# The first expert of a routed layer multiplied raw in column tiles, with the branch ahead of it

## The edit

The counts are made and the branch taken before the first expert. In the branch with the mixed item the first expert (at most 32 rows, exactly one expert over 128) is no longer split: each half is multiplied raw in float32, its four contraction blocks in four column tiles of 32 columns each, so that one bank holds four partial sums; ScalarE copies the bank, and TensorE adds the four parts by products with `fold_t`, four identities of 32 stacked. Its slots come free when TensorE is done with a half. The down products put two contraction blocks of each output half into column tiles, and the scatter adds them. The three narrow experts that remain are unrolled instead of looped over. The other branch keeps the old first item and the loop.

```diff
+NARROWS = NE - 2 - SMALLS
+COPY_AFTER = {AT[(kind, j, 1)]: (kind, j) for kind in "GU" for j in range(FT)}
+FOLD_AFTER = {AT[("U", j, 1)] + 2: j for j in range(FT)}
+NEXT_GATHER_AFTER = {AT[("U", 4, 0)] - 2: 0, AT[("U", 5, 0)] - 2: 1}
+FIRST_GATES_AFTER = AT[("G", 6, 0)]
...
             sp.wait_ge(items_ready, 1)
-            narrow = sp.value_load(counts_i[0:1, 0:1], min_val=MIN_NARROW, max_val=MAX_NARROW)
             wide = sp.value_load(counts_i[0:1, 1:2], min_val=0, max_val=1)
...
             with sp.If(wide > 0):
+                for n in range(RAW_SLOTS, NH):
+                    sp.wait_ge(unit_done, n - RAW_SLOTS + 1)
+                    half(0, *HALVES[n], n % RAW_SLOTS)
+                sp.wait_ge(items_ready, 2)
+                for i in range(NARROWS):
+                    e = sp.value_load(order_i[0:1, i + 1:i + 2], min_val=0, max_val=NE - 1)
+                    for n in range(NH):
+                        if i == 0 and n < RAW_SLOTS:
+                            sp.wait_ge(unit_done, NH - RAW_SLOTS + n + 1)
+                        else:
+                            sp.wait_ge(lo_ready, i * NH + (n - RAW_SLOTS + 1))
+                        half(e, *HALVES[n], n % RAW_SLOTS)
...
+                link(v.scalar_tensor_tensor(there, lone, 1.0, there, ALU.is_equal, ALU.mult))
+                link(v.tensor_tensor(there, there, begins, ALU.mult))
+                v.tensor_copy(counts_i[:, 1:2], there).then_inc(items_ready, 1)
...
-            LISTS = {2: gates, 4: counted, 7: chosen, 9: placed_rows, 11: row_masks, 13: item_table, 15: item_order}
-
+            LISTS = {9: placed_rows, 11: row_masks, 13: item_table, 15: item_order}
+
+            gates()
+            counted()
+            chosen()
...
+            def first_product(n):
+
+                kind, j, h = HALVES[n]
+                s = n % RAW_SLOTS
+                w = ring[:, s * HW:(s + 1) * HW]
+                pe.wait_ge(raw_in[s], (n // RAW_SLOTS + 1) * 16)
+                if kind == "D":
+                    if h == 0:
+                        pe.wait_ge(trio_h, j + 1)
+                    for c in range(2):
+                        for s2 in range(2):
+                            t = 32 * (c + 2 * s2)
+                            ins = mm(psum[4 + s2][t:t + 32, :], h0[:, j % 2, 2 * h + c, :],
+                                     w[:, c * D + s2 * 512:c * D + s2 * 512 + 512], start=j == 0 and h == 0, stop=j == FT - 1 and h == 1)
+                else:
+                    if n < 2:
+                        pe.wait_ge(picks_copied, n + 1)
+                    bank = psum[(0 if kind == "G" else 2) + j % 2]
+                    for k in range(4):
+                        ins = mm(bank[32 * k:32 * k + 32, :], x0[:, 4 * h + k, :], w[:, k * 512:(k + 1) * 512], start=h == 0, stop=h == 1)
+                ins.then_inc(unit_done, 1)
+
+            def first_fold(j):
+
+                pe.wait_ge(trio_x, 2 * j + 2)
+                if j == 0:
+                    pe.wait_ge(picks_made, 1)
+                if j:
+                    pe.wait_ge(trio_h, j)
+                for g in range(2):
+                    for k in range(4):
+                        o = j % 2 * T + g * P + k * TINY
+                        ins = mm(psum[6][:, o:o + TINY], ug0[:, j % 2, g, k * P:(k + 1) * P], fold_t[:, :], start=True, stop=True)
+                ins.then_inc(trio_t, 1)
...
+            def first_item():
+
+                for n in range(NH):
+                    first_product(n)
+                    if n in FOLD_AFTER:
+                        first_fold(FOLD_AFTER[n])
+                    if n in NEXT_GATHER_AFTER:
+                        g = NEXT_GATHER_AFTER[n]
+                        if g:
+                            pe.wait_ge(xl_ready, 1)
+                        gather(2 * TB, g)
+                    if n == FIRST_GATES_AFTER:
+                        pe.wait_ge(picks_made, FIRST_MADE)
+                        pe.wait_ge(xl_ready, 2)
+                        for tb in range(TB):
+                            ins = nc.tensor.transpose(psum[7][:, tb * P:(tb + 1) * P], gat0[:, tb, :, :].rearrange("p g c -> p (g c)"), ident[:, :])
+                        ins.then_inc(picks_used, 1)
...
+            pe.wait_ge(items_ready, 1)
+            wide = pe.value_load(counts_i[0:1, 1:2], min_val=0, max_val=1)
             with pe.If(wide > 0):
-                mixed_item(narrow)
+                first_item()
+                for i in range(NARROWS):
+                    narrow_item(i, i - 1 if i else None, 1)
+                mixed_item(NARROWS)
             with pe.Else():
-                last_combine(narrow)
+                narrow_item(0)
...
```

More of the change, by code:

```diff
@@ L159 @@
 SMALLS = 3
-MIN_NARROW, MAX_NARROW = NE - 1 - SMALLS, NE + 3
+MAX_NARROW = NE + 3
 MAX_ROWS = NE + 4
@@ L666, in final_gain @@
                 sp.dma_start(fin_g[:, :], final_g.rearrange("(a n) -> a n", a=1).broadcast_to([P, D])).then_inc(fg_in, 16)
[L668 to L676, removed]
+            for n in range(RAW_SLOTS):
+                if n < 2 * EARLY_SLOTS and n % 2 == 0:
+                    m = len(STREAM) - EARLY_SLOTS + n // 2
+                    name, count = consumed(m)
+                    sp.wait_ge(CONSUMED[name], count)
+                half(0, *HALVES[n], n)
@@ L697, in _ @@
                 final_gain()
             with sp.Else():
+                for n in range(RAW_SLOTS, NH):
+                    sp.wait_ge(lo_ready, n - RAW_SLOTS + 1)
+                    half(0, *HALVES[n], n % RAW_SLOTS)
+                sp.wait_ge(items_ready, 2)
+                narrow = sp.value_load(counts_i[0:1, 0:1], min_val=NE, max_val=MAX_NARROW)
+                with sp.Fori(1, narrow) as i:
+                    e = sp.value_load(order_i[0:1, bass.ds(i, 1)], min_val=0, max_val=NE - 1)
+                    for n in range(NH):
+                        sp.wait_ge(lo_ready, i * NH + (n - RAW_SLOTS + 1))
+                        half(e, *HALVES[n], n % RAW_SLOTS)
@@ L1113, in y_high, with narrow_item @@
                 act.activation(yx_hi[:, :], y_exp[:, h * 512:(h + 1) * 512], ACT.Copy).then_inc(yxh_ready, 1)
-            def narrow_item(i, p=None):
-                first = p is None
+            def narrow_item(i, p=None, lead=0):
+                first = p is None and not lead
                 for n in range(NH):
                     s = n % RAW_SLOTS
-                    act.wait_ge(raw_in[s], (i * (NH // RAW_SLOTS) + (n // RAW_SLOTS + 1)) * 16)
+                    act.wait_ge(raw_in[s], ((i + lead) * (NH // RAW_SLOTS) + (n // RAW_SLOTS + 1)) * 16)
                     act.wait_ge(hi_used, i * NH + n + 1)
@@ L1139, in narrow_item @@
                                            ACT.Copy).then_inc(xh_ready, 1)
-                    if n == 2 and not first:
+                    if n == 2 and p is not None:
                         y_high(p, 0)
-                    if n - 3 == COMB_SLOTS[1] and not first:
+                    if n - 3 == COMB_SLOTS[1] and p is not None:
                         y_high(p, 1)
@@ L1152, in narrow_item @@
                                        ACT.Copy).then_inc(xh_ready, 1)
[L1154 to L1160, removed]
+            def first_item():
+                for g in range(2):
+                    act.wait_ge(gath_done, g + 1)
+                    act.activation(x0[:, 4 * g:4 * g + 4, :], psum[(7, 5)[g]][:, :].rearrange("p (k s) -> p k s", k=4)[:, :, 0:TINY],
+                                   ACT.Copy).then_inc(picks_copied, 1)
+                for n in range(NH):
+                    if n in COPY_AFTER:
+                        kind, j = COPY_AFTER[n]
+                        g = "GU".index(kind)
+                        act.wait_ge(unit_done, n + 1)
+                        if j >= 2:
+                            act.wait_ge(trio_t, j - 1)
+                        act.activation(ug0[:, j % 2, g, :], psum[2 * g + j % 2][:, :], ACT.Copy).then_inc(trio_x, 1)
+                    if n in FOLD_AFTER:
+                        j = FOLD_AFTER[n]
+                        act.wait_ge(trio_t, j + 1)
+                        if j:
+                            act.wait_ge(trio_h, j)
+                        act.activation(sil0[:, :], psum[6][:, j % 2 * T:j % 2 * T + P], ACT.Silu).then_inc(trio_s, 1)
+                    if n in NEXT_GATHER_AFTER:
+                        g = NEXT_GATHER_AFTER[n]
+                        act.wait_ge(gath_done, g + 3)
+                        act.activation(xe_hi[:, 4 * g:4 * g + 4, :], psum[7][:, :].rearrange("p (k s) -> p k s", k=4),
+                                       ACT.Copy).then_inc(xh_ready, 1)
+                    if n == FIRST_GATES_AFTER:
+                        act.wait_ge(picks_used, FIRST_USED)
+                        act.activation(selT0[:, :], psum[7][:, 0:T], ACT.Copy).then_inc(picks_copied, 1)
             def last_high(p):
@@ L1650, in _ @@
             tail, main, place_3 = rt[:, 7, 1, :], rt[:, 8, 0, :], rt[:, 8, 1, :]
```

(149 more changed lines are left out.)

127 lines of the change are left out of this document (70 added, 57 removed).

## The computation

```python
def moe_swiglu(h, w_router, b_router, w_gate, w_up, w_down):
    t = h.reshape(nb * ns, d)
    logits = (t @ w_router + b_router).astype(F32)
    top_vals, top_idx = lax.top_k(logits, TOP_K)
    top_w = jax.nn.softmax(top_vals, axis=-1)
    gates = jnp.sum(jax.nn.one_hot(top_idx, N_EXPERTS, dtype=F32) * top_w[..., None], axis=1)
    out = jnp.zeros((nb * ns, d), F32)
    for e in range(N_EXPERTS):
        out = out + gates[:, e:e + 1] * swiglu(t, w_gate[e], w_up[e], w_down[e]).astype(F32)
```

## Baseline

| | |
|---|---|
| median of three runs | 1492.12 us |
| profiled execution, its own time | 1497.3 us |
| its span | 1495.5 us |
| TensorE busy (PE) | 1390.1 us, 93% |
| VectorE busy (DVE) | 941.3 us, 63% |
| ScalarE busy (ACT) | 728.0 us, 49% |
| weights and data moved | 463.47 MB, mean 310 GB/s |
| mean granted TensorE clock | 0.965 |

### Its profile

The page is one execution under the profiler, slowest core; times in us unless marked ns, Lnnn a source line. Parts: engine busy times, 40 slices in busy tenths (PEclk is TensorE's granted clock), DMA queues, the critical chain, the costliest instruction groups (busy, mean ns, idle before and its releaser), DMA issues.

```text
span 1495.5 us, 22819 instructions
## 1 busy us (share of the span) xinstructions
PE 1390.1 (93%) x8951; PEld 1027.1 (69%) x8951; DVE 941.3 (63%) x1205; ACT 728.0 (49%) x820; POOL 217.4 (15%) x251
## 2 busy tenths in 40 slices
PE   6997899999798989999999999999989898989986
PEld 4775799999766977788888888888535343434432
DVE  4698657655696569988988888988224232231321
ACT  3556645555413467777776776776213223232211
POOL 0772026552196000000000000000000000000000
PEclk8998999999888999999999999999999999989998
DMA  9964566665567489999999999999799999999996
GB/s 323 302 226 161 178 216 221 220 226 199 188 226 226 156 298 320 367 368 335 360 375 347 353 363 352 364 356 344 257 396 387 396 387 396 387 400 386 401 397 240
DMA packets 231505, 463.47 MB, mean 310 GB/s; under 512 B 18287, under 2 KB 57719, under 8 KB 231415
## 3 DMA queue, kind: packets, MB, share of 16 engines
q1 hardware_dynamic: 229879, 461.55, 85.4%
q10 hardware_dynamic: 1536, 0.68, 0.2%
HBM read 461.15 MB, written 1.05 MB: 309 GB/s over the span
## 4 chain that ended last, share of the span: by engine, by line
PE 65%; DMA 13%; DVE 9%; POOL 5%; ACT 3%; SPq 2%; issue 2%; DVEq 0%; POOLq 0%; ACTq 0%
PE bank L2050 11%; PE bank L2417 9%; PE bank L2414 9%; PE bank L2411 9%; DMA ring<-in_moe_w_gate_dram 8%; PE bank L2575 5%; PE bank L2226 4%; DMA ring<-in_moe_w_down_dram 3%; PE bank L2517 2%; DVE bank L1447 2%; DVE wlo L1769 2%; SPq L662 2%; DMA ring<-in_mod_w_dram 1%; PE bank L2378 1%; POOL prod L844 1%
## 5 line engine op out<-in xcount | busy, mean ns | idle before, releaser
L1769 DVE TENSOR_TENSOR wlo<-ring,whi 128x2048 fp32r<-128x2048 f32 x168 | 381.7, 2289 | 49.4 <-PE bank L2417 45.7
L1123 ACT ACTIVATE whi<-ring 128x2048 fp32r<-128x2048 f32 x168 | 321.3, 1919 | 105.6 <-PE bank L2414 105.6
L1846 DVE TENSOR_TENSOR wlo<-ring,whi 128x2048 fp32r<-128x2048 f32 x42 | 96.1, 2292 | 224.4 <-ACT whi L1178 219.1
L2414 PE MATMUL bank<-whi,xe_lo 128*128 128x512 f32 x448 | 175.1, 391 | 2.7 <-DVE wlo L1769 2.6
L2411 PE MATMUL bank<-whi,xe_hi 128*128 128x512 f32 x448 | 174.9, 390 | 0.0
L1178 ACT ACTIVATE whi<-ring 128x2048 fp32r<-128x2048 f32 x42 | 80.4, 1915 | 192.3 <-DMA ring<-in_moe_w_up_dram 105.8
L1365 DVE TENSOR_TENSOR ring_lo<-ring,ehi 128x2048 fp32r<-128x2048 f32 x45 | 106.3, 2362 | 62.3 <-ACT ehi L894 62.2
L2575 PE MATMUL bank<-ring,xs 128*32 128x512 f32 x896 | 105.3, 618 | 18.7 <-DMA ring<-in_moe_w_gate_dram 18.0
L2417 PE MATMUL bank<-wlo,xe_hi 128*128 128x512 f32 x448 | 119.9, 389 | 0.0
L2414 PEld LDWEIGHTS bank<-whi,xe_lo 128*128 128x128 f32 x448 | 84.1, 188 | 22.4 <-DVE wlo L1769 5.3
L2411 PEld LDWEIGHTS bank<-whi,xe_hi 128*128 128x128 f32 x448 | 84.1, 188 | 17.7 <-ACT whi L1123 0.2
(11 more groups left out here) (443 smaller groups left out, 2429.3 us busy)
## 6 DMA issues: line engine op xcount, KB each, us to landing
ring<-in_moe_w_gate_dram SPq DMA_DIRECT2D x112, 1024.0 KB, 8.2
ring<-in_moe_w_up_dram SPq DMA_DIRECT2D x112, 1024.0 KB, 8.2
ring<-in_moe_w_down_dram SPq DMA_DIRECT2D x112, 1024.0 KB, 8.9
ring<-in_mod_w_dram SPq DMA_DIRECT2D x24, 2048.0 KB, 9.8
ring<-in_ffn_w_gate_dram SPq DMA_DIRECT2D x11, 1024.0 KB, 6.7
ring<-in_ffn_w_up_dram SPq DMA_DIRECT2D x11, 1024.0 KB, 9.3
ring<-in_ffn_w_down_dram SPq DMA_DIRECT2D x11, 1024.0 KB, 5.1
ring<-in_conv_w_pw_dram SPq DMA_DIRECT2D x8, 1024.0 KB, 11.4
```

The lines of the kernel that those rows point to most:

```text
L1123: act.activation(whi[:, n % HI_SLOTS, :], ring[:, s * HW:(s + 1) * HW], ACT.Copy).then_inc(hi_ready, 1)
L1769: v.tensor_tensor(wlo[:, n % LO_SLOTS, :], ring[:, s * HW:(s + 1) * HW], whi[:, n % HI_SLOTS, :].bitcast(F32), ALU.subtract).then_inc(lo_r ...
L1846: v.tensor_tensor(wlo[:, w % LO_SLOTS, :], ring[:, s * HW:(s + 1) * HW], whi[:, w % HI_SLOTS, :].bitcast(F32), ALU.subtract).then_inc(wlo_ ...
L2414: ins = mm(o[:, :], xl, hi[:, w:w + 512], start=False, stop=False)
```

## A guess before measuring

TensorE bounds the kernel, the weight stream close behind; the first expert becomes bound by transfers. The next expert starts about 40 us earlier, less some 8 us for waits and a thinner lead: 1460 us, range 1448 to 1478.

## Measured

Faster: a run takes 2.3% less time than it did.

The changed kernel took 1458.39 us (median of four runs, 1457.8 to 1461.75), against 1493.93 us for the kernel before on the same chip. The ratio is 0.9767, 95% interval 0.9741 to 0.9792: 2.3% faster, some 35 us.

A forecast was written before the change was run, and what follows sets the result against it.

The forecast's parts named there:

- The new limit: First expert: becomes bound by transfers; fourteen halves already loaded, 28 more at 2.69 us each, 75 us, ending near 633 us.
- TensorE's share: First expert: raw products take TensorE about 0.94 us per half, some 40 us for 42 halves with folds and gathers.
- The start: Start of the first expert: with the routing list ahead of the branch, products were estimated to start near 558 us.
- The refill of the ring: Three remaining narrow experts: TensorE 2.94 us per half, stream 2.69; over 126 halves the load lead regrows by about 31 us.
- The prediction's rival: Weight stream beside the split products: it stays at 354 GB/s, leaving about 15 us of gain; no chance given.
- The 8 us taken off: After the first expert: some 8 us deducted for waits while the load lead is small and thinner at the mixed stage.
- The way to the other side: First expert over 32 rows: other branch, nine narrow items of 123.3 us, about 1,680 us; slower overall given 0.06.

## Afterwards

### Why the prediction was right

The kernel became 35 us faster because the first expert stopped being bound by TensorE. Its 127.0 us before became 83.6 us, a difference of 43.4 us, of which 35.6 us were left at the end of the span. With only the raw products undone, and the early branch and the unrolled experts kept, the kernel took 1501.86 us, slower than the kernel before (ratio 1.0056, 1.0034 to 1.0078). So the raw products gave all of the gain, and the early branch and the unrolling none.

**The new limit: right.** The prediction put the raw expert's end at the pace of the transfers: fourteen halves in the ring, 28 more at 2.69 us each. The chain goes over to the transfers at 575 us, the stream runs at 394 to 398 GB/s, and the last product ended at 634.3 us for a forecast of 633. With half of the bytes in those 28 halves the kernel took 1428.25 us, and the expert 55.3 us with TensorE always busy; so it was the transfers that set the 83.6 us.

**TensorE's share: right in kind, somewhat small.** The forecast was 0.94 us per half, some 40 us in all, in which the folds and gathers were named but had no price. A half cost 0.89 us in four tiles, but the seven folds 13 us and the gathers 4 us, and the whole came to 55 us. The miss did not show in the time, because the transfers took longer. That it could be hidden rests on the column tiles: with the gate and up products raw in one tile, one after the other, a half took 3.46 us, 3.9 times as long, and the kernel 1500.42 us. The Trainium skill, in "TensorEngine Tiling (Array Packing)", Theoretical Speedup, gives up to four times for a small dimension of at most 32; this case comes within a few per cent of it.

**The start: mis-sized by 4 us, and made up for by luck.** The prediction estimated that lists and branch would let the products start near 558 us. They started at 554.1 us: the raw path needs only small copies of the gathered rows after the branch, and TensorE stood 1.7 us behind the gathers. Three kernels that are the same up to there started at 551.1, 552.0 and 555.9 us. The size depends on what follows the branch: with the first expert split again, ScalarE's rounding of the first half had to wait for the branch, and TensorE stood 6.5 us. The 4 us did not come off the end, because the transfers set it. The ring had been full, the first new load was issued at 555.2 us, when the first half had been multiplied, and the stream ran at its full rate only from 558 us on. From its first to its last product the expert took 80.2 us, where the forecast had 75, so that its end lies within 1.3 us of the forecast because two misses cancelled. The next expert's first product then came 3.4 us later, where 7 us had been allowed.

**The refill of the ring: right.** The prediction let the empty ring fill up again during the three split experts, since TensorE needs 2.94 us per half there and the stream 2.69. From 640 to 900 us the stream moved 393 GB/s beside the split, where it had moved 358 before (354 from 800 to 900 us): the 354 was TensorE's pace and no limit of the transfers. At 900 us and after it slowed, as the ring filled, and around the start of the mixed item both kernels show the same 144 and then 388 GB/s. The prediction's rival, a stream that stays at 354 GB/s with 15 us of gain left, is refuted by this.

**The 8 us taken off: right in size, wrong in cause.** They stood for waits while the ring is thin and a thinner lead in the mixed stage. The loss was 7.4 us, 6.1 in the second expert and 1.3 behind it, and the ring has no visible part in the 6.1. After 60 us at the pace of the transfers TensorE's granted clock was 0.57 when the second expert began, and its first two halves took 2.8 us more than at full clock. With TensorE kept busy by throwaway products until then, the clock was 1.00 and the second expert took 126.8 us instead of 129.3. With half of the bytes in the first expert's later loads, and with its products in one column tile, the second expert also started at full clock and took 126.5 us. So 2.5 to 2.8 us are the clock's. The other 3.3 us stay in all of them, and 3.0 us of them are the scatter of the first expert's results: four raw products stand in the second expert, each of which lengthens its half by 1.2 to 1.3 us, where the split products of the next scatter lengthen theirs by 0.5 us. The prediction had no term for either. The cause of the 1.3 us stays open. It is not the emptied ring: with the products in one column tile, where TensorE and not the stream set the first expert's pace, the time from the mixed item to the end was 446.2 us, against 446.3.

**The way to the other side: not taken.** What the prediction named as the strongest reason for a longer time was a first expert of more than 32 rows, with every expert narrow and about 1,680 us. The trace shows the raw products running, so that branch was not taken with these inputs.

### What to carry to other kernels

When a stage is bound by an engine and the stream behind it is only some per cent slower, find the price of the next limit before counting the engine work saved: here the expert's 127 us, nearly all of them TensorE's, would have become the 55 us that TensorE now needs, but the time stopped at 84, where 28 transfers take over. A ring emptied by a fast stage need cost nothing later if the stages behind it run slower than the stream for long enough to fill it: multiply the difference per load by the number of loads (here 0.25 us by 126 loads, 31 us, the time of eleven halves). A branch moved ahead of a stage costs what the first engine after it used to do early, so look at what each engine had begun before the branch's operands were there.

### What the runs showed of the hardware

- Waiting for transfers cost TensorE clock. From 600 to 640 us, with TensorE busy for 30.3 of 40 us and idle in gaps of 1.5 us and a last one of 3.4 us, the granted clock was 0.70, and 512-column matmuls started every 0.43 us (the 1.2 GHz level) instead of every 0.23 us (2.4 GHz) when the next expert came. With throwaway products in the gaps of the last eight halves the clock was 1.00 at that point. The Trainium skill, in "TensorE: Matmul & The Clock Gate", Wait — 56ns, not 53.3ns?, has 426.7 and 215.7 ns from start to start of back-to-back matmuls of 512 columns at the two levels; the trace agrees with the first and is 5% above the second.
- Float32 products of few columns were not cheap. A fold of eight products of 32 columns took 1.90 us, more than the raw products of two halves in four tiles (1.78 us), which stream 512 columns each. In a fold the engine's weight loads of 128x128, one for each instruction, were busy for 1.86 of the 1.90 us; a raw product's loads are 128x32. That the loads set the fold's time fits this, but no run tested it by itself.
- The time from issue to landing of a 1024 KB load rose from 8.2 to 13.4 us in the median while the stream became faster: here it went with how many loads were queued, and not with how fast they went.
